# Two reordered ends of a decoder block: the first two tiles' values, squares and loads, and the output projection's weights walked backward

### What is the reference?

```python
def reference(x, ...):                       # x: (4, 4096, 2048) float32
    h = rmsnorm(x, norm_mix_g)
    z = h @ w_in                             # q, k, v, forget gates, zu, zv
    attn = forgetting_attention(q, k, v, log_sigmoid(z_f + b_f))   # 8 heads of 128
    gm = chunked_spatial_gating(zu, zv, ...)                       # 8 heads, chunks of 128
    merged = concat(rmsnorm(attn), rmsnorm(gm))
    x = x + merged @ w_out                   # 2048 x 2048
    h2 = rmsnorm(x, norm_ffn_g)
    a = relu(h2 @ w_ff1)                     # 2048 -> 8192
    x = x + (a * a) @ w_ff2                  # 8192 -> 2048
    return rmsnorm(x, norm_final_g)
```

### Which lines change?

The values of tile 0 get a staging buffer of their own (`vst0`, in the space where the transformed tile 3 comes later). All scalings and the first half of the squares of tile 1 stand where they can be done during tile 0's second half; `x_sum` of tiles 0 and 1 moves inside their first half, ahead of chunk 12, and that of tile 3 from key group 1 to key group 5 of tile 2. The first loads of `x` are put among those of the value weights. In the output projection the second tile of each pair takes the pieces of `w_out` in the opposite order, so a pair has 13 loads and not 16, and a slot is chosen by which comes free first. `x`, the squares and the chunks of the first feed-forward product of that tile follow the same order; the finished tile 0 is scaled and stored backward, and the stores of tile 1 are moved behind the first feed-forward groups of the second pair.

```diff
+    OUTS = 13
+    PIECES = OUTS + 8 * NFG
...
+    def out_weight(piece):
+        r = piece % PIECES
+        return r if r < 8 else 12 - r
+
+    def k_of(t, i):
+        return 15 - i if t % 2 else i
...
-    def p_out(t, k):
-        return PIECES * (t // 2) + 8 * (t % 2) + k // 2
+    def p_out(t, i):
+        if t % 2 == 0:
+            return PIECES * (t // 2) + i // 2
+        return PIECES * (t // 2) + (7 - i // 2 if i < 6 else 5 + i // 2)
...
+    slot_of, before_in_slot, loads_through = [], [], []
+    holds = [-1, -1, -1]
+    for piece in range(N_PIECES):
+        slot = min(range(3), key=lambda k: (groups_through(holds[k]) if holds[k] >= 0 else k - 3))
+        slot_of.append(slot)
+        before_in_slot.append(holds[slot])
+        holds[slot] = piece
+        loads_through.append(sum(slot_of[k] == slot and is_out(k) == is_out(piece) for k in range(piece + 1)))
...
+    vst0 = at(oH[3], "vst0", [128, NH, 4, 128], BF16)
...
-            for i in range(4):
-                load_xq(0, i)
+            load_xq(0, 0)
+            load_xq(0, 1)
             e.dma_start(out=bfb[:], in_=bf_d[0:1, :].partition_broadcast(128)).then_inc(s_bf, 16)
-            e.wait_ge(s_wv[1][1], 16)
+            e.wait_ge(s_wv[0][0], 16)
+            load_xq(0, 2)
+            e.wait_ge(s_wv[0][1], 16)
+            load_xq(0, 3)
+            e.wait_ge(s_wv[1][2], 16)
...
+                if before_in_slot[piece] >= 0:
+                    e.wait_ge(s_g, groups_through(before_in_slot[piece]))
+                e.dma_start(out=wring[slot_of[piece]][:], in_=w_out_b[out_weight(piece)]).then_inc(s_wo[slot_of[piece]], 16)
...
+            for piece in range(8, OUTS):
                 load_out(piece)
 
-            def store_out(t, i):
-                e.wait_ge(s_fo, 16 * t + 4 * (i + 1))
+            def store_out(t, n):
+                i = 3 - n if t == 0 else n
+                e.wait_ge(s_fo, 16 * t + 4 * (n + 1))
...
             store_out(0, 0)
+            store_out(0, 1)
             load_out(o2 + 4)
-            store_out(0, 1)
-            load_out(o2 + 5)
             store_out(0, 2)
             store_out(0, 3)
-            for i in range(2):
+            load_out(o2 + 5)
+            for i in (3, 2, 1, 0):
                 e.wait_ge(s_out[0][i], 16)
                 load_x(3, i)
-            load_out(o2 + 6)
-            store_out(1, 0)
-            for i in range(2, 4):
-                e.wait_ge(s_out[0][i], 16)
-                load_x(3, i)
-            store_out(1, 1)
-            load_out(o2 + 7)
-            store_out(1, 2)
-            store_out(1, 3)
-            for piece in range(o3, o3 + 8):
+                if i == 2:
+                    load_out(o2 + 6)
+            for piece in range(o2 + 7, o2 + OUTS):
                 load_out(piece)
+            e.wait_ge(s_g, g_f1(1, 0, 3) + 1)
+            for n in range(4):
+                store_out(1, n)
...
+                    if half == 0 and c == 12:
+                        x_sum(oi)
...
+                        if c == 0:
+                            bank_free(n)
...
-                        if i == (6 if oi == 1 else 1) and oi >= 1 and nxt < NT:
+                        if i == {1: 6, 2: 5}.get(oi, 1) and oi >= 1 and nxt < NT:
...
-                    x_sum(oi)
...
-            def outproj(t, k, halves=(0, 1)):
-                p = p_out(t, k)
+            def outproj(t, i):
+                p = p_out(t, i)
                 banks = op_banks(t)
-                j = k % 2
-                if j == 0 and 0 in halves:
-                    e.wait_ge(s_wo[p % 3], 16 * loads_through(p))
-                if k >= len(banks):
-                    e.wait_ge(s_opa, 16 * t + k - len(banks) + 1)
+                j = k_of(t, i) % 2
...
-                e.activation(out=vst[:, 3 * pi:3 * pi + heads, b, :], in_=ps[use_bank[n]][:, 0:heads * 128].rearrange("p (h d) -> p h d", d=128),
+                e.activation(out=(vst0 if oi == 0 else vst)[:, 3 * pi:3 * pi + heads, b, :], in_=ps[use_bank[n]][:, 0:heads * 128].rearrange("p (h d) -> p h d", d=128),
...
-                if kind in "vf" and oi >= 1:
+                if kind in "vf" and oi >= 2:
...
-                    elif oi >= 1:
+                    elif oi >= 3:
                         x_rsqrt(oi + 1)
                     for pi in range(NPG):
                         store_k(tt, pi, 2 * oi + pi)
+                        if oi in (1, 2) and pi == 0:
+                            x_rsqrt(oi + 1)
...
+                            if oi == 0 and k == 6:
+                                for pr in range(4):
+                                    x_square(1, pr)
...
-                        for pr in range(8):
+                        for pr in range(4, 8):
...
+                if oi == 3 and c0 == 0:
+                    e.wait_ge(s_vst, 32)
...
-                        for pr in range(8):
-                            x_scale(1, 2 * pr, 2 * pr + 2)
+                        for i in range(4):
+                            x_scale(1, 4 * i, 4 * (i + 1))
+                            if i in (0, 1):
+                                first_squares(1, 2 * i)
+                                first_squares(1, 2 * i + 1)
+                        for pr in range(4, 8):
                             first_squares(1, pr)
+                    if oi == 1:
                         first_constants()
...
+            def outproj_add(t, i):
+                k = k_of(t, i)
+                if i % 4 == 0:
...
+                k = 15 - n if t == 0 else n
```

More of the change, by code:

```diff
@@ L131, in is_out @@
     def is_out(piece):
-        return piece < NP * PIECES and piece % PIECES < 16
-    def loads_through(piece):
-        return sum(k % 3 == piece % 3 and is_out(k) == is_out(piece) for k in range(piece + 1))
+        return piece < NP * PIECES and piece % PIECES < OUTS
+    def out_weight(piece):
[3 more added lines that the diff above has]
+        return 15 - i if t % 2 else i
     def halves_in_turn(p, fg):
         return p == NP - 1 and fg == NFG - 1
-    def p_out(t, k):
-        return PIECES * (t // 2) + 8 * (t % 2) + k // 2
+    def p_out(t, i):
+        if t % 2 == 0:
+            return PIECES * (t // 2) + i // 2
+        return PIECES * (t // 2) + (7 - i // 2 if i < 6 else 5 + i // 2)
     def p_f1(p, fg, pc):
-        return PIECES * p + 16 + 8 * fg + pc
+        return PIECES * p + OUTS + 8 * fg + pc
     def p_f2(p, fg, k, hf):
-        return PIECES * p + 16 + 8 * fg + 4 + k // 4 + (4 * hf if halves_in_turn(p, fg) else 0)
+        return PIECES * p + OUTS + 8 * fg + 4 + k // 4 + (4 * hf if halves_in_turn(p, fg) else 0)
     def g_op(t):
@@ L175, in groups_through @@
         r = piece - PIECES * p
-        if r < 16:
+        if r < 5:
             return GROUPS * p + 2 * (r + 1)
-        fg = min((r - 16) // 8, NFG - 1)
-        r -= 16 + 8 * fg
+        if r < OUTS:
+            return GROUPS * p + 16 + 2 * (8 - r if r < 8 else r - 4)
+        fg = min((r - OUTS) // 8, NFG - 1)
+        r -= OUTS + 8 * fg
         done = GROUPS * p + 32 + 48 * fg
@@ L657, in _ @@
             load_out(3)
-            load_x(1, 0)
+            load_x(1, 3)
             load_out(4)
+            load_x(1, 2)
+            load_out(5)
             load_x(1, 1)
-            load_out(5)
-            load_x(1, 2)
             load_out(6)
@@ L666, in _ @@
             load_out(7)
-            load_x(1, 3)
+            load_x(1, 0)
             store_mst(3)
-            for piece in range(8, 16):
+            for piece in range(8, OUTS):
                 load_out(piece)
-            def store_out(t, i):
-                e.wait_ge(s_fo, 16 * t + 4 * (i + 1))
+            def store_out(t, n):
+                i = 3 - n if t == 0 else n
+                e.wait_ge(s_fo, 16 * t + 4 * (n + 1))
                 e.dma_start(out=out_d[t][:, 4 * i:4 * i + 4, :], in_=x1_tile(t)[:, 4 * i:4 * i + 4, :]).then_inc(s_out[t % 2][i], 16)
@@ L699, in _ @@
             load_mTg(2)
-            o2, o3 = p_out(2, 0), p_out(3, 0)
+            o2 = p_out(2, 0)
             for piece in range(o2, o2 + 4):
@@ L959, in _ @@
                 by_feature("q", t, pi, j, hT[t], q_steps[n], att)
-            def outproj(t, k, halves=(0, 1)):
-                p = p_out(t, k)
+            def outproj(t, i):
+                p = p_out(t, i)
                 banks = op_banks(t)
-                j = k % 2
-                if j == 0 and 0 in halves:
-                    e.wait_ge(s_wo[p % 3], 16 * loads_through(p))
-                if k >= len(banks):
-                    e.wait_ge(s_opa, 16 * t + k - len(banks) + 1)
+                j = k_of(t, i) % 2
+                if i % 2 == 0:
+                    e.wait_ge(s_wo[slot_of[p]], 16 * loads_through[p])
+                if i >= len(banks):
+                    e.wait_ge(s_opa, 16 * t + i - len(banks) + 1)
                 elif t == 3:
                     e.wait_ge(s_opa, 16 * 3)
[L971 to L979, removed]
+                bank = ps[banks[i % len(banks)]]
```

(61 more changed lines are left out.)

6 lines of the change are left out of this document (removed).

### Where does the old version spend its time?

The page is one execution under the profiler, slowest core; times in us unless marked ns, Lnnn a source line. Parts: engine busy times, 40 slices in busy tenths (PEclk is TensorE's granted clock), DMA queues, the critical chain, the costliest instruction groups (busy, mean ns, idle before and its releaser), DMA issues.

```text
span 3242.7 us, 46142 instructions; the slowest of 8 cores (3221.8 to 3242.7 us)
## 1 busy us (share of the span) xinstructions
PE 3101.5 (96%) x14908; PEld 1477.1 (46%) x15183; DVE 1420.1 (44%) x2284; ACT 889.5 (27%) x1413; POOL 939.8 (29%) x963
## 2 busy tenths in 40 slices
PE   5899999999998999999999999997999999999996
PEld 3455555444444444444444444443444444444442
DVE  3222323663446356656666565436232232233226
ACT  3123122662232244343434434131101000100112
POOL 1224220221003356566555655142200000000005
PEclk9999999999999999999999999998999999999998
DMA  9384517663125545555545554647444444444436
GB/s 205 104 192 117 163 50 141 126 135 72 40 91 208 145 91 107 99 101 107 108 97 103 104 92 88 141 107 259 117 74 74 75 77 78 78 79 78 73 72 180
DMA packets 95144, 360.72 MB, mean 111 GB/s; under 512 B 10048, under 2 KB 32704, under 8 KB 63168
## 3 DMA queue, kind: packets, MB, share of 16 engines
q0 software_dynamic: 26304, 167.82, 29.4%
q1 hardware_dynamic: 48672, 170.00, 18.2%
q10 hardware_dynamic: 19936, 19.92, 1.8%
HBM read 481.41 MB, written 52.49 MB: 165 GB/s over the span
## 4 chain that ended last, share of the span: by engine, by line
PE 89%; DMA 4%; DVE 3%; issue 2%; ACT 1%; POOL 1%; SPq 0%; DVEq 0%; POOLq 0%; ACTq 0%
PE ps L1083 27%; PE ps L1065 27%; PE ps L788 12%; PE ps L758 4%; PE ps L867 4%; PE ps L797 3%; PE ps L855 3%; PE ps L974 3%; PE ps L977 3%; DVE X L1703 1%; PE ps L775 1%; DMA wring<-w_out_b 1%; DMA Wv<-w_v 1%; PE ps L875 1%; DMA wring<-w_ff 1%
## 5 line engine op out<-in xcount | busy, mean ns | idle before, releaser
L1065 PE MATMUL ps<-h2T,wring 128*128 128x512 bf16 x4004 | 921.6, 381 | 10.0 <-DMA wring<-w_ff 5.5
L1083 PE MATMUL ps<-aT,wringb 128*128 128x512 bf16 x4013 | 916.2, 380 | 5.7 <-DVE X L1726 1.5
L1065 PEld LDWEIGHTS ps<-h2T,wring 128*128 128x128 bf16 x4096 | 401.3, 98 | 484.6 <-issue 14.7
L1083 PEld LDWEIGHTS ps<-aT,wringb 128*128 128x128 bf16 x4096 | 399.8, 98 | 477.1 <-issue 4.3
L1866 POOL TENSOR_TENSOR accm<-accm,Pm 128x512 f32<-128x512 f32 (+3 forms) x416 | 436.0, 1048 | 207.8 <-ACT Pm L1242 184.3
L1726 DVE TENSOR_TENSOR X<-X,ps 128x512 f32<-128x512 f32 x512 | 344.8, 684 | 322.7 <-PE ps L1083 322.5
L788 PE MATMUL ps<-hT,W 128*128 128x512 bf16 x2004 | 476.4, 381 | 3.6 <-DVE Tq L1483 0.7
L1242 ACT ACTIVATE Pm<-Tm,NEGF 128x512 bf16<-128x512 f32 x448 | 302.6, 676 | 499.9 <-DVE Tm L1483 268.0
L1483 DVE SCALAR_TENSOR_TENSOR Tm<-ps,Fm 128x512 f32<-128x512 f32 x448 | 283.3, 633 | 298.6 <-PE ps L855 258.2
L1351 ACT ACTIVATE aT<-ps 128x512 bf16<-128x512 f32 x256 | 152.2, 594 | 857.2 <-DVE ps L1721 856.8
L1721 DVE SCALAR_TENSOR_TENSOR ps<-ps,R 128x512 f32<-128x512 f32 x256 | 178.7, 698 | 449.3 <-PE ps L1065 448.2
(11 more groups left out here) (165 smaller groups left out, 2161.4 us busy)
## 6 DMA issues: line engine op xcount, KB each, us to landing
wringb<-w_ff POOLq DMA_DIRECT2D x68, 1024.0 KB, 8.1
wring<-w_ff POOLq DMA_DIRECT2D x64, 1024.0 KB, 8.8
wring<-w_out_b SPq DMA_DIRECT2D x32, 1024.0 KB, 6.4
xq<-x_ext SPq DMA_DIRECT2D x16, 1024.0 KB, 13.9
xq<-x_own SPq DMA_DIRECT2D x16, 1024.0 KB, 6.9
X<-x_own SPq DMA_DIRECT2D x16, 1024.0 KB, 10.4
out<-X SPq DMA_DIRECT2D x16, 1024.0 KB, 5.2
KVm<-KTs SPq DMA_DIRECT2D x56, 256.0 KB, 4.3
```

Source lines behind the costliest of these rows:

```text
L1065: ins = e.matmul(ps[PS_FF[m_f1(p, fg, n) % 3]][:], lhsT=wring[piece % 3][:, c, j * 128:(j + 1) * 128], rhs=h2T[hf][:, c, :], start=(c == 0 ...
L1083: ins = e.matmul(ps[PS_FF[m % 3]][:], lhsT=wring2[piece % 3][:, c, j * 128:(j + 1) * 128], rhs=aT[:, hf, c, :], start=(c == 0), stop=(c == 7))
```

### What were the times without the change?

| what | value |
|---|---|
| time, median of 3 runs | 3242.14 us (3240.47 to 3242.2) |
| profiled execution's own time | 3244.36 us |
| its span, slowest core (all cores) | 3242.7 us (3221.8 to 3242.7) |
| TensorE busy | 3101.5 us, 96% |
| VectorE, ScalarE, GpSimd busy | 44%, 27%, 29% |
| granted clock of TensorE, mean, slowest core | 0.985 |
| stretch 0 to 112.2 us (values 0 and 1): TensorE busy | 69.42 us |
| stretch 112.2 to 234 us (keys 0, keys 1, tile 2): TensorE busy | 116.93 us |
| stretch 978 to 1107 us (output projection, tiles 0 and 1): TensorE busy | 116.87 us |
| stretch 2183 to 2325 us (output projection, tiles 2 and 3): TensorE busy | 116.98 us |

### Faster or slower?

New time over old: 0.9886, so faster.

The kernel with the change takes 3202.96 and 3206.11 us where before it took 3240.47 to 3242.2: a ratio of 0.9886, 95% interval 0.9864 to 0.9907, so about 37 us less.

What follows compares the result with a forecast made beforehand. The prediction took TensorE, busy for 96% of the span, as the bound, with only idle stretches and half-clock matmuls to win. 12 + 6 + 7 + 14 = 39 us off 3242.14 gives about 3204; it predicted 3205 us, range 3195 to 3219.

Steps and rivals of the forecast that it cites:

- First stretch: Values of tiles 0 and 1: second staging buffer, early squares and sums inside the half shorten 26.9 us, winning 12 us.
- The first loads: Start of the kernel: ordering the first loads moves no bytes away, so it was given nothing.
- The later sum of tile 3: Keys of tile 2: asking for tile 3's sum of squares four feature groups later removes about 6 us.
- The first pair's output projection: Tile 1's first piece already lies in the ring, but VectorE's last gating steps limit the gain to about 7 us.
- The second pair's output projection: Backward walk finds three pieces in the ring; 14 us counted of about 22, as pieces 4 and 5 may come late.
- rival forecast of 3246 us: Late x loads starve the first tile and late pieces 4 to 7 eat the gains; chance of slower overall 0.02.

### Why was the prediction right, and where its steps were wrong?

The prediction was 3205 us (3195 to 3219), faster. The change measured 3203.0 and 3206.1 us, where the kernel before took 3240.5 to 3242.2, ratio 0.9886 (0.9864 to 0.9907). The total is right, but two of its reasons are not, and its terms missed in both directions.

**The main cause.** The largest single part of the gain is that the keys of tile 0 start at 98.0 us and not at 110.7 (medians of the eight cores). Before, three things ended close together and held the second half of tile 1's values. The store of tile 0's values had to land before ScalarE could copy into the one staging buffer; it landed near 91 us. VectorE's gate logits, which read the same banks, stood behind constants that needed the load of the spatial weights, and ended at 93.2 us. And the first half itself, paced by scalings and squares, had its sums only at 87.0 us. VectorE's timeline of the kernel before, on the slowest core, has the constants first (6.70 us idle until the load landed) and the logits behind them:

```profile
91.36 0.15 DVE L1460 TENSOR_SCALAR par<-par 128x1 f32<-128x1 f32 x1 [6.70 <-DMA wsTf<-wsT]
...
92.62 0.62 DVE L1467 SCALAR_TENSOR_TENSOR LF<-ps,Rcol,bfb 128x8 f32<-128x8 f32 x4
```

Three runs show that the gain needs more than one removal. With the whole change but one staging buffer for tiles 0 and 1, the keys started at 110.9 us. With the whole change but the constants put back ahead of the logits, they started at 110.5. With the second buffer alone added to the old kernel, they started at 111.8. So once the squares, scalings and sums are moved, each of the two removals is worth all 12.7 us if the other is there, and nothing if it is not.

The share of the moved squares, scalings and sums is not shown, as they were not taken out by themselves. An estimate from the run with the second buffer alone: its copies were done at 90.57 us and its second half started at 93.85, held by the logits, so the two removals without the moved work would win about 3 us, and the other 9 or 10 need the moved work too.

**First stretch (values of tiles 0 and 1), forecast 12 us, measured 12.7.** The prediction named the wait for the store and the pacing by VectorE. The step that failed is that it took ScalarE's wait for the store, until 90.97 us, for the last thing that held the second half, as the profile put TensorE's wait down to ScalarE's copies. VectorE's logits held the same banks until 93.2 us, and the prediction did not name the constants ahead of them. That the size came out is luck: the change happened to remove this third wait as well, and without that the stretch would have won nothing.

The sum of this term has a flaw too. It counted 13 us of matmuls, 2.51 us to empty six banks and 2 us of sums against 26.9 us, which leaves 9.4 us; the 12 come out only with the 2.53 us of idle time ahead of them. Measured on the slowest cores, the stretch from tile 1's first matmul to its second half fell from 26.9 to about 16.4 us, and the emptying of six banks did not stay, as forecast. TensorE now waits for each bank by itself and starts 0.44 us after the first half, while ScalarE's copies run from 80.71 to 83.22 us. A further 1.4 us came from the clock, which the prediction did not price in this stretch: the 96 matmuls of the second half took 18.05 us before and 16.65 after.

**The first loads, forecast nothing.** On the metric this holds: with the old order of these loads and the rest of the change the kernel took 3205.7 us, in one execution. The reason given, that the order moves no bytes away, leaves out when they arrive. With the old order the median core reached the keys 2.9 us earlier (95.1 against 98.0) and the slowest 1.4 us later (101.4 against 100.0). Holding back two quarters of tile 0's x delays tile 0's sum to 40 us, and in exchange tile 1 is fed more evenly. Whether a mixture would win is open.

**The later sum of tile 3, forecast 6 us, measured 5 to 6.** On top of the keys' 12.7 us the values of tile 3 start a further 6.1 us earlier. With the sum alone put back to its early place they start 5.1 us later (217.6 against 212.5), and the kernel takes 3208.8 and 3209.5 us. The cause is the one forecast, TensorE idle for a sum asked for too early and matmuls at half clock behind it.

**The first pair's output projection, forecast 7 us, measured 7.1.** The prediction said that the backward walk finds tile 1's first pieces in the ring, and that VectorE would then be the limit. With a forward walk and everything else of the change this projection took 129.0 us, with the backward walk 122.2. What remains is 3.45 us of idle time, ended by an addition that stands behind VectorE's last gating steps, as forecast.

**The second pair's output projection, forecast 14 us, measured 9.** The step that failed is the cause. The prediction credited two waits of 10.46 and 8.37 us to a backward walk that finds three pieces in the ring. These waits lie in tile 2, which is walked forward in both kernels; the three pieces serve tile 3, which did not wait for its weights before either. What shortened tile 2 from 81.6 to 73.3 us was mostly the order of stores and loads in the queue, above all the stores of tile 1, moved behind the projection. With that order put back and the backward walk kept, tile 2 took 79.7 us and the kernel 3209.9 to 3213.0. With the new order and a forward walk it took 75.3 us.

The size was too large because more pieces come late than was charged. On the slowest core TensorE waits 4.97 and 2.77 us for pieces 4 and 5, where before it waited 1.47 for both, and half clock adds 1.6 us; that they now stand behind more stores of tile 0 was foreseen, as 4 to 5 us. Pieces 6 and 7, the two waits that the prediction wanted gone, still cost 2.73 and 1.67 us.

**Why the total came out.** Forecast 12 + 6 + 7 + 14 = 39. Measured where the second pair's feed-forward starts, in the median of the cores, 12.7 + 6.1 + 7.1 + 9.1 and about half a us elsewhere, 35.5. The slowest core won 39.9 us there (2325.2 to 2285.3), since it lay 9.4 us behind the median before and only 5.0 after, and the time fell by 37. So part of what the second pair fell short was made up by a smaller spread of the cores, which the prediction did not consider.

**The other side.** The rival forecast of 3246 us, in which late loads of x starve the first tile, did not come. TensorE waited 4.34 us for scaled x and 3.92 us for the squares in tile 0, and the rest of the first stretch won more than that.

### What carries over to other kernels?

Where several waits end at about the same time, the profile names one, and one removed alone may be worth nothing, as the second buffer was here. Look at what every engine is doing at that moment, here ScalarE, VectorE and the loads, and price the removals together. Order the work of an engine so that a load needed only later (the constants here) never stands ahead of work that frees buffers. Before crediting a change of order, check in which tile the wait lies: moving stores that nobody waits for behind a phase short of bandwidth was worth 6.4 us in this second pair, the three saved loads at most 2.

### What did the runs show of the hardware that was not expected?

The landing times near 91 us are those of a busy DMA system. This is the view of DMA from 50 to 95 us of the kernel with the whole change but one staging buffer (kilobytes each, median us to landing):

```profile
W<-w_in POOLq DMA_DIRECT2D x2, 2048.0 KB, 27.2
xq<-x_ext SPq DMA_DIRECT2D x4, 1024.0 KB, 13.2
Vs<-vst ACTq DMA_DIRECT2D x1, 1024.0 KB, 23.0
wsTf<-wsT SPq DMA_DIRECT2D x1, 512.0 KB, 39.6
```

A store of 1 MB took 23 us and a load of half a megabyte 39.6. In the kernel before, the DMA engines were busy for 93% of the time from 65 to 92 us, and after the change for 95%; the store took 23.9 and 24.6 us. The change did not make these transfers faster, it took them out of the way. The Trainium skill, page "DMA: Bandwidth & Descriptors", section "Queues, rings and completion order", says that each DMA engine takes its queue rows in turn, a packet at a time. The trace agrees in so far as transfers of three queues were under way together and all took long. No run here isolates it, and the half megabyte also stands behind the loads of x in its own queue. The same page, section "Bandwidth", has 6.15 us of DMA time for a 1 MB load that GpSimd issues. Here the 1 MB pieces of out weights, issued by SyncE, took 5.9 us from issue to landing in the median, and all loads into the same ring between 4.7 and 21.4.

Half clock came back after some short gaps: after 4.97 us without a matmul eight matmuls took 3.44 us instead of 1.89 and after 3.45 us 3.57, but after 2.77 and 2.73 us 1.89. So the two longer gaps cost 1.6 and 1.7 us more than their own length. In the first stretch, from 65 to 92 us, the granted clock was 0.87 before the change, with TensorE busy for 16.9 us, and 1.00 after, with 25.4. The Trainium skill, page "TensorE: Matmul & The Clock Gate", part 1, says that the throttled clock is the default and activity releases it; the trace agrees with these two pairs of numbers.
